# A two-layer decoder trunk on eight cores: the first norm factor's chain placed inside the first products, the rope angles moved to the seventh head, one weight chunk issued ahead of the masks

**Profile.** The page is one execution under the profiler, slowest core; times in us unless marked ns, Lnnn a source line. Parts: engine busy times, 40 slices in busy tenths (PEclk is TensorE's granted clock), DMA queues, the critical chain, the costliest instruction groups (busy, mean ns, idle before and its releaser), DMA issues.

```text
span 556.9 us, 9065 instructions; the slowest of 8 cores (550.0 to 556.9 us)
## 1 busy us (share of the span) xinstructions
PE 516.0 (93%) x3678; PEld 451.3 (81%) x3678; DVE 298.4 (54%) x480; ACT 264.0 (47%) x467; POOL 103.8 (19%) x122
## 2 busy tenths in 40 slices
PE   2969699999999999899999999999999989999884
PEld 2849599999878888889999999999897768776253
DVE  3843962464364365698988787655862351111013
ACT  3826362753353354697666666444563252222021
POOL 4020000000000001462544445100663000110000
PEclk9989889999999999999999999999999979999997
DMA  8962127050041000699997666666249999999990
GB/s 219 340 223 77 77 85 219 1 194 35 0 152 77 1 2 1 195 310 341 342 354 272 228 227 235 248 241 235 108 161 317 328 342 338 345 342 335 308 348 21
DMA packets 18376, 114.48 MB, mean 206 GB/s; under 512 B 2448, under 2 KB 3216, under 8 KB 5280
## 3 DMA queue, kind: packets, MB, share of 16 engines
q1 hardware_dynamic: 18336, 113.91, 60.2%
HBM read 113.62 MB, written 0.28 MB: 205 GB/s over the span
## 4 chain that ended last, share of the span: by engine, by line
PE 79%; DVE 8%; DMA 8%; issue 3%; ACT 2%; SPq 0%; POOLq 0%; POOL 0%; DVEq 0%; ACTq 0%
PE ps L1541 22%; PE ps L1542 10%; PE ps L1552 9%; DMA w_raw<-in_w 6%; PE ps L1529 3%; PE ps L1468 3%; PE ps L1398 3%; PE ps L1399 3%; PE ps L1400 3%; PE ps L1497 2%; PE ps L1510 2%; PE ps L1409 2%; PE ps L1410 2%; PE ps L1411 2%; PE ps L1493 2%
## 5 line engine op out<-in xcount | busy, mean ns | idle before, releaser
L965 DVE TENSOR_TENSOR w_lo<-w_raw,w_hi 128x1024 fp32r<-128x1024 f32 x108 | 147.4, 1401 | 32.8 <-ACT w_hi L649 32.7
L649 ACT ACTIVATE w_hi<-w_raw 128x1024 fp32r<-128x1024 f32 x108 | 108.6, 1051 | 25.8 <-PE ps L1542 22.1
L1541 PE MATMUL ps<-x_two,w_hi 128*128 128x384 f32 x352 | 100.6, 360 | 1.2 <-issue 1.2
L1542 PE MATMUL ps<-x_two,w_lo 128*128 128x192 f32 x352 | 88.1, 250 | 0.0
L1541 PEld LDWEIGHTS ps<-x_two,w_hi 128*128 128x128 f32 x352 | 66.1, 188 | 1.4 <-issue 1.4
L1542 PEld LDWEIGHTS ps<-x_two,w_lo 128*128 128x128 f32 x352 | 67.2, 191 | 0.0
L1552 PE MATMUL ps<-w_raw,x 128*64 128x256 f32 x416 | 50.0, 381 | 0.2 <-DVE x L1323 0.2
L1541 PE MATMUL ps<-hid_two,w_hi 128*128 128x384 f32 x176 | 50.1, 359 | 0.0
L1542 PE MATMUL ps<-hid_two,w_lo 128*128 128x192 f32 x176 | 44.1, 250 | 0.0
L1552 PEld LDWEIGHTS ps<-w_raw,x 128*64 128x64 f32 x416 | 28.6, 137 | 11.5 <-DVE x L1323 0.6
L589 POOL TENSOR_TENSOR g_buf<-g_buf,r_tok 128x384 f32<-128x384 f32 (+1 forms) x22 | 23.9, 1085 | 71.4 <-ACT g_buf L935 37.1
(11 more groups left out here) (227 smaller groups left out, 1058.4 us busy)
## 6 DMA issues: line engine op xcount, KB each, us to landing
w_raw<-in_w SPq DMA_DIRECT2D x102, 1024.0 KB, 14.7
x_win<-in_x SPq DMA_DIRECT2D x4, 512.0 KB, 9.8
f_keys<-forget_cumsum SPq DMA_DIRECT2D x8, 256.0 KB, 7.2
w_raw<-in_w SPq DMA_DIRECT2D x2, 512.0 KB, 8.0
fox_mask_f<-in_fox_mask SPq DMA_DIRECT2D x1, 512.0 KB, 15.9
sb_mask_f<-in_sb_mask SPq DMA_DIRECT2D x1, 384.0 KB, 15.4
out<-result SPq DMA_DIRECT2D x2, 128.0 KB, 1.8
ple_in<-in_p SPq DMA_DIRECT2D x1, 192.0 KB, 13.0
```

The source lines that it names most:

```text
L649: act.activation(w_hi[split_slot(n)][:, HALF_CHUNK[e]], w_raw[raw_slot(n)][:, HALF_CHUNK[e]], ACT.Copy).then_inc(w_hi_done, 1)
L965: ins = dve.tensor_tensor(w_lo[split_slot(n)][:, cs], w_raw[raw_slot(n)][:, cs], w_hi[split_slot(n)][:, cs].bitcast(F32), ALU.subtract)
L1541: pe.matmul(outp, w_hi[split_slot(n)][:, c0:c0 + P], both.rearrange("q e n -> q (e n)"), start=first and a == 0, stop=False, skip_group_ch ...
L1542: ins = pe.matmul(outp[:, 0:KEPT], w_lo[split_slot(n)][:, c0:c0 + P], both[:, 0, :], start=False, stop=last and a == len(kts) - 1, skip_gr ...
```

**Starting point.**

- median of 3 runs: 558.02 us (557.95 to 559.75)
- the profiled execution, its own time: 558.58 us
- its span on the slowest core (core 0): 556.9 us
- spans of the eight cores: 550.0 to 556.9 us
- PE busy: 516.0 us, 93% of the span
- DVE busy: 298.4 us, 54%
- ACT busy: 264.0 us, 47%
- POOL busy: 103.8 us, 19%
- the chain that ended last: PE 79%, DVE 8%, DMA 8%, issue 3%, ACT 2%

**Computes.**

```python
def reference(x, p, positions, norm_mix, ..., ple_w_gate):      # x (1, 512, 1024), DEPTH = 2
    h = x
    for i in range(2):
        hn = rmsnorm(h, norm_mix[i])       # x * rsqrt(mean(x*x) + EPS) * gain
        if i == 0:
            proj = hn @ ev_w_in            # q, k, v of 8 forgetting heads, q, k, v of 8 stick-breaking heads, 8 forget gates
            mix = concat(forgetting_attention(...), stick_breaking_attention(...)) @ ev_w_out
        else:
            proj = hn @ od_w_in
            q, k = rope(q, positions), rope(k, positions)      # cos and sin of positions * inv_freq
            mix = sliding_window_sink_attention(q, k, v, sinks) @ od_w_out
        h = h + mix
        h = h + swiglu(rmsnorm(h, norm_ffn[i]))
        h = h + sigmoid(rmsnorm(h, norm_ple[i]) @ ple_w_gate[i]) * (p[i] @ ple_w_proj[i])
    return rmsnorm(h, norm_final)
```

**Patch.** Six edits. `square_sums(0)` stands inside the first V product, ahead of its last feature tile. The first K product is made by a function of its own, in two halves of four feature tiles, with `spread_factor(0)` between them; its first half waits only for the first half of chunk 2's `w_lo` (a new semaphore), and DVE puts `spread(0)` between the two halves of `split_lo(2)`. POOL waits for the diagonal before it casts the sliding-window mask and copies `h`. ACT keeps V ahead of the factor, casts the first mask after V and the second after `keep_factor(0)`; PE waits for the first mask alone. SP issues chunk 3 ahead of the masks. `rope_angles()` moves from head 0 to the end of head 6's list on DVE (`s == 6`), with its buffers where the float masks lie, so that it waits for both casts.

```diff
-    angle = at("angle", [P, 2, KEPT], F32, O + 9)
-    turns = at("turns", [P, 2, KEPT], F32, O + 10.5)
-    turns_i = at("turns_i", [P, 2, KEPT], I32, 103 + 2)
+    angle = at("angle", [P, 2, KEPT], F32, O)
+    turns = at("turns", [P, 2, KEPT], F32, O + 1.5)
+    turns_i = at("turns_i", [P, 2, KEPT], I32, O + 3)
...
             load(1)
             load(2)
+            load(3)
             sp.dma_start(sb_mask_f[:, :, :], t["sb_mask"]).then_inc(mask_in[0], 16)
...
             sp.dma_start(inv_freq, t["inv_freq"]).then_inc(freq_in, 16)
-            load(3)
...
             pool.wait_ge(r_done, 1)
+            pool.wait_ge(diag_done, 1)
             pool.wait_ge(mask_in[2], 16)
...
             split_hi(1)
             split_hi(2)
-            for i, (mask, mask_f) in enumerate(((sb_mask, sb_mask_f), (fox_mask, fox_mask_f))):
-                act.wait_ge(mask_in[i], 16)
-                act.activation(mask[:, :, :], mask_f[:, :, :], ACT.Copy).then_inc(masks_done, 1)
             act.wait_ge(consts, 10)
             act.activation(neg_tri[:, :], neg_tri_f[:, :], ACT.Copy)
             act.activation(neg_ones[:, :], neg_ones_f[:, :], ACT.Copy).then_inc(neg_done, 1)
-            keep_factor(0)
             for b in range(KB_):
                 keep_v(0, b)
+            act.wait_ge(mask_in[0], 16)
+            act.activation(sb_mask[:, :, :], sb_mask_f[:, :, :], ACT.Copy).then_inc(masks_done, 1)
+            keep_factor(0)
+            act.wait_ge(mask_in[1], 16)
+            act.activation(fox_mask[:, :, :], fox_mask_f[:, :, :], ACT.Copy).then_inc(masks_done, 1)
             split_hi(3)
...
+                    if n == 2 and e == 0:
+                        ins.then_inc(w2_half, 1)
...
                 dve.wait_ge(freq_in, 16)
+                dve.wait_ge(masks_done, 2)
...
             mean(0)
-            split_lo(2)
+            split_lo(2, [0])
             spread(0)
+            split_lo(2, [1])
...
-                if s == 0:
-                    rope_angles()
...
                 if s:
                     keep_output_lo(s - 1)
+                if s == 6:
+                    rope_angles()
...
             def project_first_v():
                 for kt in range(KT):
+                    if kt == KT - 1:
+                        pe.wait_ge(consts, 4)
+                        square_sums(0)
...
+            def project_first_k():
+                bank = piece_bank("qk", 0, 1)
+                for half in range(2):
+                    pe.wait_ge(*((w_lo_done, splits(2)) if half else (w2_half, 1)))
+                    ins = product(ps[:, bank, :], 2, lambda kt: kt * CW, lambda kt: xw_hi[:, kt, :], lambda kt: xw_lo[:, kt, :],
+                                  range(4 * half, 4 * half + 4), None, half == 0, half == 1)
+                    if half == 0:
+                        spread_factor(0)
+                ins.then_inc(qk_ready, 1)
+
             project_first_v()
-            pe.wait_ge(consts, 4)
-            square_sums(0)
             project_qk(0, 0)
-            spread_factor(0)
-            project_qk(0, 1)
+            project_first_k()
...
-            pe.wait_ge(masks_done, 2)
+            pe.wait_ge(masks_done, 1)
```

More of the change, by code:

```diff
@@ L285, in hybrid_trunk @@
         w0_in, w0_scaled = [sem(f"w0_in_{i}") for i in range(2)], sem("w0_scaled")
+        w2_half = sem("w2_half")
         gains_in, consts_in, pos_in, freq_in, valid_in = (sem(n) for n in ("gains_in", "consts_in", "pos_in", "freq_in", "valid_in"))
```

**Outcome.** The kernel now needs 1.7% less time.

The changed kernel took 548.25, 548.51 and 550.87 us, with a median of 548.51, and a fourth execution took 599.96 us. In some executions of every kernel part of the cores is granted a lower clock and takes longer, so only the others are compared here, and in the experiments the spans of cores whose mean granted clock was at least 0.976. The kernel before, run beside it, took 558.88 us (557.95, 559.75, 558.02, 561.02). The ratio is 0.9828, with an interval from 0.9803 to 0.9853: 9.6 us gained, between 8.2 and 11.0 (the two medians are 10.4 apart). Forecast were 10.26 us and 547.8 us. The profiled execution took 548.51 us; the sum had it at 548.3.

The account below looks back on a forecast made before the run. PE was taken as the bound, standing mostly behind DVE's `diag_win` and `k_pad` in the first 200 us. Terms 4.35 + 4.45 + 1.46 = 10.26 us took the median from 558.02 to 547.8 us, range 545.8 to 551.5.

Parts of the forecast that it names:

- The start, 4.35 us: First PE stall, before the spread and K: `k_pad` of head 0 starts at 35.77 instead of 40.12 us.
- The angles, 4.45 us: Second PE stall: with the angles gone from head 0, K(0,3)'s `k_pad` starts 4.45 us sooner.
- The clock behind them, 1.46: Head 2's scores run at full clock after only 1.0 us of PE idle, so `front(2)` gains 1.46 us more.
- The cover at head 8: Spare time before head 8's scores after the moved angles: 1.4 us; beyond it PE waits one for one.
- `output0(1)`: the step that failed: PE's idle before `output0(1)` grows from 0.69 to about 1.4 us without losing the clock; otherwise 1.46 us is lost.
- the sixth row of the table: Distance from `keep_output_lo(1)` to DVE's first step on head 8's scores: forecast unchanged at 57.32 us, measured 58.89.
- Late return (1): Rival: transfers in the last 157 us give 2 to 6 us back, 550 to 554 us; chance 0.13.
- The clock (2): Rival: clock falls in the 1.0 us idle before head 2's scores, 549.3 us; chance 0.07.
- The start (3): Rival: spread at its old price (+1.2) or late second half of `w_lo` (+0.2 and more), 548.0 to 549.2 us; chance 0.07.
- Head 8 (4): Rival: moved angles run late or longer and 1.6 us remain on PE at head 8, 549.4 us; chance 0.03.
- No gain (5): Rival: first mask lands so late that ACT's list stands before `r_win`, 556.3 to 559.7 us; chance 0.03.
- Slower by the stream (6): Rival: cores reach the final stream in closer step and its rate falls; at 8%, 560.4 us; chance 0.04.

Follow-up runs that it names:

- spread ahead: Changed kernel with the first K product in one piece again and `spread_factor(0)` between Q and K: 545.35 +/- 0.74 us mean span.
- masks first: Changed kernel with chunk 3 behind the masks again in SP's list, POOL's wait kept: 544.26 +/- 1.23 us mean span.
- POOL free: Changed kernel without POOL's new wait for the diagonal: 544.71 +/- 0.89 us mean span.
- squares behind V: Changed kernel with the sums of squares behind the whole first V product again, K's halves kept: 545.19 +/- 0.90 us mean span.
- both undone: Changed kernel with the sums of squares behind V and the spread ahead of an undivided K, POOL's wait kept: 544.82 +/- 1.34 us mean span.
- the start alone: Changed kernel with `rope_angles()` back in head 0: 550.22 +/- 0.54 us mean span, 4.0 us less than the kernel before.
- the three kernels without idle there: Changed kernel plus, cumulatively: output ahead of gates' sum, 541.89 us; `split_lo(4)` behind `keep_qk(0, 3)`, 541.36; Q(0,2) ahead of head 0's scores, 539.00.

**Why the prediction came out as it did.**

**The start, 4.35 us: 4.2 on core 0's account.** The chain came as worked out, except that the diagonal took 0.88 us where I had kept the old 2.65. The spread did run at full clock: its two records are 1.02 us long, and they overlap K's next pass, which is recorded from 31.71 on for 0.80. From 31.25 to the pass after that one (32.34) it is 1.09 us, of which one pass is 0.23: the spread costs 0.86, as taken. But the sum does not say which of the edits the gain hangs on, and the runs show that they stand in for each other. Squares inside V, K in halves and POOL's keeping off the diagonal: any one of the three can go and the distance stays at 9.0 to 9.1 us (for POOL this rests on one core, core 6 of the run without its wait, whose 10.50 us at the lower clock were those of its neighbour with a short diagonal). With the two edits on PE both gone, the short diagonal alone still holds 3.0 of the 4.2 us. The forecast gave POOL's wait no gain, and beside the edits on PE it has none. What the edits on PE bring with a long diagonal and only one of them in place was not run. On the mean of the eight cores the start gained 3.9 us (12.98 to 9.10), less than on core 0, since cores 3, 5 and 7 had kept their clock before.

**Why the diagonal is short.** I had read only the sum of its four parts in the earlier trace rows. Taken singly (count, shortest, median and longest in ns, first and last start), before, core 0:

```profile
L986 DVE TENSOR_SCALAR diag_win<-ident,small x4: 364/515/1496, 29.3 to 31.3; 128x128 f32<-128x128 f32 x4
```

after, core 1:

```profile
L991 DVE TENSOR_SCALAR diag_win<-ident,small x4: 281/282/288, 26.8 to 27.4; 128x128 f32<-128x128 f32 x4
```

and POOL's two casts with the masks ahead of chunk 3, core 0:

```profile
L533 POOL CAST swa_mask<-swa_mask_f x2: 342/778/1215, 27.2 to 28.3; 128x192 bf16<-128x192 f32 x2
```

One part of the diagonal took 1496 ns, as long as POOL's copy beside it (1.46 us, started 0.05 us earlier): it stood still for the whole copy. In the third row it is POOL's cast that took 1215 ns instead of 342, beside a subtraction that had started 0.20 us earlier and kept its 1.22 us. In both, the instruction that started first kept its time and the other stood. The Trainium skill, SBUF — State Buffer, section "SBUF: two separate sides", says that the port pair that VectorE and GpSimd share is an exclusive lock for a whole instruction, held by whichever starts first. These two traces agree with it. So what I weighed before the run (the subtraction would end later by up to the copy's length) named the right pair of engines and the wrong loser, for the subtraction was there first. In the changed kernel they did not even meet on core 1, since POOL's cast waited 2.45 us for its mask, until 29.18, and the subtraction was done at 28.78; on cores 3 to 5 they met, and there the first of the two casts took 0.74 to 1.11 us while the subtraction kept its 1.22.

**The angles, 4.45 us: 4.47. The clock behind them, 1.46: 1.47.** Both as worked out, and shown by themselves by the kernel with nothing but the angles. The cover at head 8 is 1.25 us instead of the 1.4 that I had worked out, and doubling the angles shows what lies beyond it.

**`output0(1)`: the step that failed.** I wrote that PE's idle there would grow to 1.4 us, "still short of the 1.64 that kept the clock". The idle was 1.38, but the clock fell on two of the eight cores, cores 1 and 5, and these are the slowest two of the run (546.8 and 546.5 us): 57.3 became 58.9 us behind it. Over all profiles with an idle of 1.38 us there, it fell on 23 of the 65 cores that came to it at full clock (kernel before 0 of 1; changed kernel 2 of 8 and 5 of 6; angles alone 2 of 8; spread ahead 3 of 6; masks first 5 of 8; angles twice, POOL free and squares behind V 2 of 6, 2 of 6 and 2 of 8; both undone 0 of 8). With the 0 to 0.69 us that seven cores of the kernel before and six of the start alone had there it fell on none of 13, and in the three kernels without idle there on none of 18. I had one observation of a harmless idle and took its length for a bound; the 1.65 us before head 0's scores never cost the clock in any of these profiles, though it is longer. What differs is what came before: ahead of `output0(1)` PE had idled 0.99 us some 12 us earlier and 1.65 us some 22 us before that. Whether that is the cause was not isolated; removing the 1.38 alone is enough to end the falls. Had I put the term in (a third of the cores, 1.6 us each, and the slowest core decides), the sum would have been 10.26 - 1.6 = 8.7 us. The measured gain, between 8.2 and 11.0 us, holds both sums: it is the sixth row of the table and not the time that shows the miss.

**The rivals.** Late return (1): the rest of the span is 411.8 us in the mean of the eight cores, after 411.6: false. The clock (2): it fell on none of the cores in the 1.0 us before head 2's scores, but it did fall behind an idle that no rival named. The start (3): the spread cost 0.86 us and nothing was late: false. Head 8 (4): no wait. No gain (5): ACT's first mask cast started at 28.27 without a wait. Slower by the stream (6): 290 GB/s became 297 over the late stretch, false.

**What is open.** Why the same idle costs the clock on one core and not on the next, and why the kernel with both edits undone showed no fall. The account of the whole closes: 9.4 us by the means of the spans, and 9.8 by the means over the cores of the three distances from Q to `front(2)`, less about 0.5 for the falls, are the same within what these runs can resolve.

**What to carry to other kernels.**

Find the last instruction of a chain that is slower than its size allows, and look at its parts one by one beside the neighbouring engine: here keeping POOL off one DVE instruction by itself held 3.0 of the 4.2 us that all edits of the start brought together. When several edits cover the same stall, undo them in pairs too, for undone singly each of them looks worthless. When a stall is taken away, list the next idle on the same engine and ask what it costs: three small reorderings that filled 1.38, 0.99 and 1.65 us of idle raised the gain from 9.4 to 14.5 us. When a stretch of idle was harmless once, that is one observation and no bound, and the slowest core is the one on which it is not harmless.

**What the runs showed of the hardware.**

- Idle of 1.38 us before `output0(1)` cost TensorE its full clock on 23 of 65 cores and 1.6 us each time, while 1.65 us before head 0's scores cost it on none.
- The diagonal's part on VectorE and the copy on GpSimd, and the cast on GpSimd and the subtraction on VectorE, did not run side by side: one stood for the whole instruction of the other (1496 ns against 281, 1215 against 342). With starts 0.05 and 0.20 us apart, the one that started first lost nothing; a lead of 0.03 us in the records did not help (a part of the diagonal took 454 ns on core 6 of the run without POOL's wait).
- A product of 512 columns in f32 costs PE 0.86 us at full clock where it adds to other work, against 2.08 us after a fall.
- The sums of squares inside V made PE wait for DVE's squares on 4 of 80 profiled cores, by 0.24 to 1.24 us: a small risk of that edit. Where it was 1.24 us, on core 0 of the kernel with the angles twice, the clock fell behind it (0.60 granted from 23 to 27 us), and from Q to `k_pad` it was 9.97 us instead of 9.1. Its row, and its window in the columns as above:

```profile
22.15 1.02 PE L1431 MATMUL ps<-ones,sq_win 128*128 128x1 f32 x8 [1.24 <-DVE sq_win L1025]
```

```profile
23.00:27.00 4.00, 4.00 (x15) 3.48 (x15) 3.08 (x8) 2.45 (x6) 1.86 (x1) 0.60 0.99 335
```
